# Last gate step of a decoder block in two column halves, last output multiplications reordered, buffers realigned

**Profiler page.** How to read it: one execution, slowest core, us unless ns; L and a number is a source line. 1 busy time by engine, 2 the same in 40 slices (tenths; PEclk the granted TensorE clock), 3 DMA queues, 4 the chain that set the end, 5 groups by cost and what they waited for, 6 DMA issues and landing times.

```text
span 1766.3 us, 24722 instructions
## 1 busy us (share of the span) xinstructions
PE 1746.7 (99%) x8980; PEld 1481.7 (84%) x8980; DVE 1299.6 (74%) x2239; ACT 707.7 (40%) x1089; POOL 951.0 (54%) x742
## 2 busy tenths in 40 slices
PE   8999999999999999999999999999999999999998
PEld 6777788888878888888999999888888888888886
DVE  7455522448799998975999999446888888888974
ACT  7443332344332222232433334344444444444464
POOL 6422244334337687777777777525666666563200
PEclk9999999999999999999999999999999999999999
DMA  6222132347774544433454544658999999999821
GB/s 205 96 67 66 48 107 96 107 155 292 248 262 135 166 146 146 148 125 108 151 167 144 167 157 156 226 199 305 371 375 375 367 374 371 372 354 380 315 84 48
DMA packets 155577, 361.16 MB, mean 204 GB/s; under 512 B 32064, under 2 KB 73024, under 8 KB 155328
## 3 DMA queue, kind: packets, MB, share of 16 engines
q1 hardware_dynamic: 100976, 257.47, 42.2%
q0 software_dynamic: 34816, 67.41, 10.7%
q10 hardware_dynamic: 19664, 34.70, 5.3%
HBM read 298.44 MB, written 61.01 MB: 204 GB/s over the span
## 4 chain that ended last, share of the span: by engine, by line
PE 96%; ACT 1%; DVE 1%; issue 0%; DMA 0%; ACTq 0%; DVEq 0%
PE pair L843 22%; PE pair L615 18%; PE pair L617 17%; PE pair L616 17%; PE pair L865 5%; PE pair L866 5%; PE pair L864 5%; PE pair L666 1%; PE pair L725 1%; PE pair L745 1%; PE pair L807 1%; PE pair L715 1%; PE pair L852 0%; PE pair L942 0%; ACT wh L1043 0%
## 5 line engine op out<-in xcount | busy, mean ns | idle before, releaser
L569 POOL DMA_INDIRECT gates<-gate_val,gate_at x384 | 456.5, 1189 | 153.5 <-issue 114.7
L552 POOL TENSOR_TENSOR wl<-raw,wh 128x1024 fp32r<-128x1024 f32 x85 | 205.9, 2429 | 314.2 <-ACT wh L1043 314.2
L1043 ACT ACTIVATE wh<-raw 128x1024 fp32r<-128x1024 f32 x283 | 297.7, 1056 | 159.3 <-PE pair L617 142.0
L615 PE MATMUL pair<-wh,act_h 128*128 128x512 f32 x768 | 299.2, 390 | 0.0
L616 PE MATMUL pair<-wl,act_h 128*128 128x512 f32 x768 | 299.1, 389 | 0.0
L617 PE MATMUL pair<-wh,act_l 128*128 128x512 f32 x768 | 299.1, 389 | 0.0
L1633 DVE TENSOR_TENSOR wl<-raw,wh 128x1024 fp32r<-128x1024 f32 x198 | 240.6, 1219 | 61.3 <-ACT wh L1043 60.6
L588 POOL DMA_INDIRECT picked<-score_dram,score_at x128 | 147.6, 1153 | 169.8 <-PE pair L617 115.2
L843 PE MATMUL pair<-hh,wh 128*128 128x512 f32 x576 | 224.7, 390 | 1.4 <-ACT scores L1223 0.8
L843 PE MATMUL pair<-hl,wh 128*128 128x512 f32 x576 | 224.4, 390 | 0.0
L843 PE MATMUL pair<-hh,wl 128*128 128x512 f32 x576 | 224.3, 389 | 0.0
(11 more groups left out here) (279 smaller groups left out, 3447.1 us busy)
## 6 DMA issues: line engine op xcount, KB each, us to landing
raw<-stream SPq DMA_DIRECT2D x338, 512.0 KB, 4.3
score_dram<-gout ACTq DMA_DIRECT2D x128, 256.0 KB, 2.4
gates<-zeros SPq DMA_DIRECT2D x48, 512.0 KB, 5.8
score_in<-score_dram SPq DMA_DIRECT2D x128, 192.0 KB, 6.4
gate<-gates SPq DMA_DIRECT2D x128, 192.0 KB, 6.8
gates<-gate_val,gate_at POOLq DMA_INDIRECT x384
x<-xT SPq DMA_DIRECT2D x4, 512.0 KB, 6.6
picked<-score_dram,score_at POOLq DMA_INDIRECT x128, 5.7
```

The source lines that it names most:

```text
L552: nc.gpsimd.tensor_tensor(wl[:, n % SL, :], raw[:, n % RAW, :], wh[:, n % SL, :].bitcast(F32), ALU.subtract).then_inc(lo_done, 1)
L569: nc.gpsimd.indirect_dma_start(gate_list, bass.IndirectOffsetOnAxis(ap=gate_at[:, r, k:k + 1], axis=0), gate_val[:, r, k:k + 1], None).the ...
L615: nc.tensor.matmul(out, ah, bh, start=start, stop=False)
L1043: nc.scalar.activation(wh[:, n % SL, :], raw[:, n % RAW, :], ACT.Copy).then_inc(hi_done, 1)
```

**Starting point.**

| | before |
|---|---|
| time, median of 3 | 1767.68 us |
| profiled execution: time / span | 1768.01 us / 1766.3 us |
| TensorE busy | 1746.7 us, 99% |
| VectorE / ScalarE / GpSimd busy | 74% / 40% / 54% |
| TensorE's share of the chain that ended last | 96% |
| mean granted TensorE clock | 0.998 |

**Reference program.**

```python
attn = forgetting_attention(q, k, v, f_logit + b_f)      # 8 heads x 64
conv = gb * causal_depthwise_conv(gc_in * xc, conv_w)
y_br = einsum('nbsc,ncd->nbsd', stack([attn, conv]), w_branch)
x = x + sum(sigmoid([g_attn, g_conv]) * y_br) @ w_out
x = x + peer(rmsnorm(x, g_ffn), ...)                     # experts chosen by product keys
ple_gate = sigmoid(rmsnorm(x, g_ple) @ w_ple_gate)
x = x + ple_gate * (p @ w_ple_proj)
return rmsnorm(x, g_final)
```

**Patch.** The last gate step (tile 3, right half) becomes two steps of 256 columns, each with its own matmuls, sigmoid, multiplication, addition and square; the sum of the last square gets a buffer of its own and is added in the root's activation, the other sums going in as its bias. The first of the last four output multiplications is moved ahead of the scaling of the last tile. `token` grows from 16 to 128 bytes for each partition and `gsum` from 64 to 128, a `last_sum` of 4 bytes is new and `spare` grows by 4 bytes; this moves the buffers allocated after them.

```diff
+STEPS = [(half, i, 0, T) for half in range(2) for i in range(TT)]
+STEPS[-1:] = [(1, TT - 1, 0, T // 2), (1, TT - 1, T // 2, T)]
...
-        token = sb("token", [P, TT], F32)
+        token = sb("token", [P, P // 4], F32)
...
-        spare = sb("spare", [P, 2 * TT + 1], F32)
+        last_sum = sb("last_sum", [P, 1], F32)
+        spare = sb("spare", [P, 2 * TT + 2], F32)
...
-        gsum = sb("gsum", [P, 2, PH], F32, rt)
+        gsum = sb("gsum", [P, 4, PH], F32, rt)
...
-            def ple_gate(half, i):
+            def ple_gate(step):
-                tile, step = END_ORDER[i], TT * half + i
+                half, i, first, end = STEPS[step]
+                tile = END_ORDER[i]
...
-                bank = psum[6 + step % 2].rearrange("p (j w) -> p j w", j=4)
+                bank = psum[6 + step % 2][:, 0:end - first].rearrange("p (j w) -> p j w", w=P)
+                js = slice(first // P, end // P)
...
-            for half in range(2):
-                for i in range(TT):
-                    ple_gate(half, i)
-                    if half == 1 and i == 2:
-                        turn3(0)
-                        turn3(1)
+            for step in range(len(STEPS)):
+                ple_gate(step)
+                if step == TT + 2:
+                    turn3(0)
+                    turn3(1)
             turn3(2)
             turn3(3)
...
+                total = ssq3[:, half, i:i + 1] if step < len(STEPS) - 1 else last_sum[:]
+                nc.scalar.activation(squares[:, 0:end - first], xt[END_ORDER[i]][:, half * T + first:half * T + end], ACT.Square,
+                                     accum_out=total).then_inc(squared3, 1)
...
-                elif step > TT + 1:
+                elif step == TT + 2:
                     std3_of(i)
+            act.wait_ge(squared3, len(STEPS))
+            act.wait_ge(bias_ready, 2)
+            nc.scalar.activation(std3[:, TT - 1:TT], last_sum[:], ACT.Sqrt, bias=bias3[:, TT - 1:TT], scale=1.0 / D).then_inc(std3_ready, 1)
...
+                elif step == TT + 3:
+                    dve.wait_ge(squared3, step + 1)
+                    nc.vector.scalar_tensor_tensor(out=bias3[:, i:i + 1], in0=ssq3[:, 1, i:i + 1], scalar=1.0 / D,
+                                                   in1=bias3[:, i:i + 1], op0=ALU.mult, op1=ALU.add).then_inc(bias_ready, 1)
+            out(2, (0,))
             scale3(3)
-            out(2)
+            out(2, (1,))
             out(3)
```

More of the change, by code:

```diff
@@ L542, in _ @@
                            allow_small_or_imprecise_dtypes=True).then_inc(consts2, 1)
-            nc.gpsimd.iota(token[:], pattern=[[P, TT]], base=0, channel_multiplier=1,
+            nc.gpsimd.iota(token[:, 0:TT], pattern=[[P, TT]], base=0, channel_multiplier=1,
                            allow_small_or_imprecise_dtypes=True).then_inc(consts2, 1)
@@ L1011, in ple_gate @@
                     last = three(bank, hh[:, c, cols], hl[:, c, cols],
-                                 weights(wh, n, 2, c % 2, "p (j k w) -> p k j w"), weights(wl, n, 2, c % 2, "p (j k w) -> p k j w"),
+                                 weights(wh, n, 2, c % 2, "p (j k w) -> p k j w")[:, js], weights(wl, n, 2, c % 2, "p (j k w) -> p k j w")[:, js],
                                  c == 0, c == DC - 1)
@@ L1443, in std3_of @@
                                      scale=1.0 / D).then_inc(std3_ready, 1)
-            for step in range(2 * TT):
-                half, i = divmod(step, TT)
+            for step, (half, i, first, end) in enumerate(STEPS):
                 nc.scalar.activation(spare[:, step:step + 1], eps[:], ACT.Sigmoid)
@@ L1450, in _ @@
                     act.wait_ge(upd_ready, step - 1)
-                nc.scalar.activation(sg[:, step % 2, :], psum[6 + step % 2], ACT.Sigmoid).then_inc(sg_ready, 1)
-                if step == 2 * TT - 1:
-                    nc.scalar.activation(spare[:, 2 * TT:], eps[:], ACT.Sqrt)
+                nc.scalar.activation(sg[:, step % 2, 0:end - first], psum[6 + step % 2][:, 0:end - first], ACT.Sigmoid).then_inc(sg_ready, 1)
+                if step == len(STEPS) - 1:
+                    nc.scalar.activation(spare[:, step + 1:step + 2], eps[:], ACT.Sqrt)
                 act.wait_ge(x3_ready, step + 1)
@@ L1456, in _ @@
                     act.wait_ge(squared3, step)
-                nc.scalar.activation(squares[:, 0:T], xt[END_ORDER[i]][:, half * T:(half + 1) * T], ACT.Square,
-                                     accum_out=ssq3[:, half, i:i + 1]).then_inc(squared3, 1)
+                total = ssq3[:, half, i:i + 1] if step < len(STEPS) - 1 else last_sum[:]
+                nc.scalar.activation(squares[:, 0:end - first], xt[END_ORDER[i]][:, half * T + first:half * T + end], ACT.Square,
+                                     accum_out=total).then_inc(squared3, 1)
                 if step == TT + 1:
@@ L1992, in scale3, with out @@
                 nc.vector.tensor_scalar(part, part, std3[:, i:i + 1], None, ALU.mult).then_inc(left3, 1)
-            def out(i):
-                for half in range(2):
+            def out(i, halves=(0, 1)):
+                for half in halves:
                     k = 2 * i + half
@@ L2010, in _ @@
                     dve.wait_ge(x3_ready, step - 1)
-                nc.vector.tensor_tensor(upd[:, step % 2, :], sg[:, step % 2, :], emb[half][:, tile, :], ALU.mult).then_inc(upd_ready, 1)
+                change = upd[:, step % 2, 0:end - first]
+                nc.vector.tensor_tensor(change, sg[:, step % 2, 0:end - first], emb[half][:, tile, first:end], ALU.mult).then_inc(upd_ready, 1)
                 dve.wait_ge(upd_ready, step + 1)
-                part = xt[tile][:, half * T:(half + 1) * T]
-                nc.vector.tensor_tensor(part, part, upd[:, step % 2, :], ALU.add).then_inc(x3_ready, 1)
+                part = xt[tile][:, half * T + first:half * T + end]
+                nc.vector.tensor_tensor(part, part, change, ALU.add).then_inc(x3_ready, 1)
                 if step == TT - 1:
```

**After the run.** Slower: a run takes 0.66% more time than it did.

| | before | after |
|---|---|---|
| time, median | 1767.7 us (8 runs, 1767.26 to 1768.12) | 1779.95 us (8 runs, 1777.58 to 1780.88) |
| ratio, 95% interval | | 1.0066, 1.0055 to 1.0077 |
| profiled execution: time / span | 1768.01 / 1766.3 us | 1780.27 / 1778.5 us |
| TensorE busy | 1746.7 us | 1760.0 us |
| mean granted TensorE clock | 0.998 | 0.998 |

The kernel became 0.7% slower. TensorE is busy 13.3 us longer at the same granted clock, and the whole difference lies in a stage that the diff doesn't mention. The first three are the expert values stage, with the weights `wh`, `wl` as moving and the activations `act_h`, `act_l` as stationary operand.

A forecast was written before the change was run, and what follows sets the result against it. The prediction took TensorE to bound the kernel, with ScalarE and VectorE setting the end only in the last 10 us. It summed 1767.7 - 1.6 (placement) + 0.6 (tail) = 1766.7 us, likely between 1764.9 and 1768.4.

The forecast's parts named there:

- the count of the prediction: Buffer starts, from sizes added in order of allocation, each buffer taken as rounded up to 32 bytes.
- The step that failed: Placement: matmuls reading buffers 32 or 64 bytes past a multiple of 128 have longer records; aligning them gains 1.6 us.
- The expected gain: On TensorE: 192 attn and conv matmuls at about 6 ns, 1.2 us; xh, scores and weight loads perhaps 0.4 us.
- The way to the other side: Longer attn and conv records come from that stage's traffic, not placement; only the tail's loss is left, 1768.3 us.
- The tail: Last gate step and output: split delays the final scale about 0.65 us, reordering returns about 0.05; loss 0.6 us.
- 0.05 us to gain: Tail: one block 2 output taken earlier frees VectorE, but the last output waits for transposes; returns about 0.05 us.

The follow-up runs named there:

- run 1: Not a run label: words of "run 1 to 2 ns faster", said of the 256-column matmuls on th, 283 to 281 ns after the change.
- act_h_out_conv_in: Kernel before with act_h moved 128 bytes off wh modulo 256, act_l kept at wh's place, attn and conv moved to it; 1780.99 us, ratio 1.0076.

**Why the prediction was wrong.**

**The main cause.** The change grew small buffers so that others start, by the count of the prediction, at multiples of 128 bytes. That moved `act_h` and `act_l`, the stationary operand of the 2,304 matmuls of the expert values stage, by 128 bytes, from the same place modulo 256 as their moving operand `wh`, `wl` to 128 bytes off it. The stage went from 526.2 to 541.3 us, with TensorE busy throughout and the clock at full. With the placement alone the kernel took 1780.47 us; with a gap of 128 bytes ahead of `act_h` in the kernel before it took 1781.31 us; with that gap in the kernel after, 1765.4 us. With `wh` moved too, so that both operands had moved by 128, the stage took 526.1 us again.

**The step that failed.** The prediction took multiples of 128 as the good place, each buffer by itself, and so counted only the buffers that had been off 128, for a gain of 1.6 us. By its count `act_h` went from one multiple of 128 to another and was given no price. What counts is the distance between the two operands of a matmul, modulo 256. Distances of 32 and 128 bytes gave records of 395 ns for most groups, 0 gave 389 to 391. The matmuls of `xh` with `wl` and of `xl` with `wh` took 394 and 391 ns at a distance of 64, and 391 and 390 at 0 after the change.

**The expected gain.** That attn and conv matmuls would speed up was wrong for the same reason: they moved from 32 to 128 bytes off `wh`, and their records stayed at 395 ns. The rows had been read rightly as a matter of place. Put at `wh`'s own place modulo 256, these matmuls took 389 ns, and all the stages ahead of the `th` matmuls together ended 1.8 us earlier. The gain that did come was in another place: the 1,344 matmuls of 256 columns on `th` run 1 to 2 ns faster with their operands 128 bytes apart (283 to 281 ns), 1.9 us in all.

**The way to the other side** that the prediction named, traffic in the branch stage, didn't matter: at `wh`'s own place the same matmuls took 389 ns in that stage. It too left the values stage out, so its 1768.3 us was 12 us short.

**The tail.** Expected was a loss of 0.6 us. The second sigmoid came 0.99 us later (1.05 expected) and the last scaling 0.47 us later (0.65 expected). From the start of that scaling to the end of the last multiplication the prediction saw 0.05 us to gain; it took 3.24 us instead of 2.88, since VectorE waited 0.77 us for the transposes. (The 1.59 us read from the trace before were their own length, not counted from the scaling, which started 0.54 us ahead of them.) TensorE had been idle for 3.26 us before them, the granted clock was 0.56 in their first 0.3 us (1773.1 to 1773.4) and 0.50 from there on, and they took 1.97 us. Before the change it was idle for 3.06 us, the clock was 1.00 in the first 0.5 us (1760.1 to 1760.6) and 0.53 in the next 0.7, and they took 1.59. With the gap ahead of `act_h` in the changed kernel it was idle for 3.26 us too, the clock was 1.00 throughout them, and they took 1.09; the fall came after their end (0.81 in 1760.2 to 1760.6).

So the last multiplication ended 0.83 us later, and still the tail was 0.3 us shorter: the stores had no term in the prediction. From the end of the last multiplication to the end of the kernel it was 3.77 us before and 2.64 after. Two things changed. The stores are further apart: with the new gate steps and every buffer where it was, it took 2.85 us. And `outb`, from which they read, lies 128 bytes further on: with the old gate steps and the gap ahead of `act_h`, it took 3.12 us. These are single profiles, good to some tenths. The split itself bought nothing: from the second block's first output multiplication to the end it was 11.63 us with the old steps and 11.54 with the new ones in the old placement, 11.07 and 11.33 in that of the change. With the split gate step and the reordered multiplications alone the kernel took 1767.94 us against 1767.85, no difference.

**What to carry to other kernels.**

Before a buffer's size is changed, list where each pair of operands that TensorE reads starts, modulo 256, and look at pairs, not at single buffers: a buffer far from the diff can change its distance. Where an aligned buffer shows the same record length as before, the alignment was not the cause, and where a group of matmuls takes 395 ns beside others at 390, a gap of some bytes is worth a try. In a stage with 2,304 matmuls some 6 ns on each became 15 us; price the largest groups first, even those that seem untouched.

**What the runs showed of the hardware.**

- Matmuls of 512 fp32r columns with 128x128 weights follow each other after 226 to 227 ns when moving and stationary operand lie at the same place modulo 256 bytes, and after 231 to 233 ns when they lie 128 bytes apart (443 and 430 to 432 starts in 100 us). Where in the chip this arises was not shown.
- In the stage that mixes `th` and `hh` matmuls of 256 columns it is reversed and smaller: 283 ns records with operands at the same place, 281 ns at 128 bytes apart.
- With `act_h` out of place and `act_l` in place (act_h_out_conv_in), all three matmuls of a product were slow (393, 395 and 397 ns).
- The place of a store's source counts as well, by more. With `outb` where it was before the change, or 256 bytes further on, the stores of the second block of tokens ran at 288 to 291 GB/s in four kernels; with it 128 bytes further on, at 345 to 347 GB/s in four others, whatever else had moved. As the stores bound only what follows the last multiplication (2.64 to 3.77 us), this is worth some tenths of a us here.
- The kernel after varied more from run to run, 1777.58 to 1780.88 us against 1767.26 to 1768.12 before. The kernel before with the gap ahead of `act_h` varied nearly as much (1779.74 to 1782.42 us), that with the placement alone did not (1780.30 to 1780.74 us). Why was not looked into.
